# Output projection inside a chunked scan, FFN weights cast from DRAM to DRAM, and a convolution tap on VectorE

**Profile.** How to read it: one execution, slowest core, us unless ns; L and a number is a source line. 1 busy time by engine, 2 the same in 40 slices (tenths; PEclk the granted TensorE clock), 3 DMA queues, 4 the chain that set the end, 5 groups by cost and what they waited for, 6 DMA issues and landing times.

```text
span 3090.4 us, 60483 instructions; the slowest of 8 cores (3073.5 to 3090.4 us)
## 1 busy us (share of the span) xinstructions
PE 2842.1 (92%) x20403; PEld 1863.2 (60%) x20620; DVE 1195.0 (39%) x1877; ACT 1231.0 (40%) x2273; POOL 1122.6 (36%) x1438
## 2 busy tenths in 40 slices
PE   4899999999788789999999996699899999999998
PEld 2444444555477667777777772234576676766765
DVE  4344676666512212566666552012222222222221
ACT  2344334444255445677767662133222221221211
POOL 4777788888523222344444444011000000000000
PEclk9999999999899999999999998799999999999999
DMA  8955555665345443122222225998321121211210
GB/s 159 211 164 156 132 131 134 148 141 147 84 73 97 86 79 70 42 63 63 60 59 63 63 53 121 231 273 266 113 62 35 42 62 42 58 39 42 62 35 28
DMA packets 410745, 308.16 MB, mean 100 GB/s; under 512 B 333776, under 2 KB 342096, under 8 KB 410448
## 3 DMA queue, kind: packets, MB, share of 16 engines
q1 hardware_dynamic: 394320, 268.61, 33.2%
q0 software_dynamic: 16128, 35.69, 7.5%
HBM read 183.15 MB, written 76.02 MB: 84 GB/s over the span
## 4 chain that ended last, share of the span: by engine, by line
PE 75%; DMA 10%; ACT 4%; issue 4%; DVE 4%; POOL 2%; SPq 1%; DVEq 0%; ACTq 0%; POOLq 0%
PE ps L805 19%; PE ps L1156 15%; PE ps L1170 14%; PE ps L886 7%; PE ps L1010 5%; PE ps L906 5%; DMA arena<-arena 4%; PE ps L895 3%; DMA arena<-xin 2%; DMA hb_scr<-arena 2%; DVE arena L1588 1%; DMA arena<-ysT_scr 1%; PE ps L845 1%; PE ps L952 1%; DMA arena<-w_in 1%
## 5 line engine op out<-in xcount | busy, mean ns | idle before, releaser
L805 PE MATMUL ps<-arena 128*128 128x512 bf16 x3019 | 686.8, 382 | 42.1 <-DVE arena L1416 22.3
L805 PEld LDWEIGHTS ps<-arena 128*128 128x128 bf16 x3104 | 300.0, 98 | 388.6 <-issue 51.9
L571 POOL TENSOR_SCALAR st<-st 128x1 f32<-128x1 f32 (+2 forms) x193 | 44.6, 231 | 1181.4 <-ACT arena L1398 868.9
L1156 PE MATMUL ps<-arena 128*128 128x256 bf16 x4096 | 451.3, 273 | 8.2 <-DMA arena<-hb_scr 8.2
L886 PE MATMUL ps<-arena 128*128 128x256 bf16 x3680 | 448.4, 277 | 0.9
L1170 PE MATMUL ps<-arena 128*128 128x512 bf16 x2000 | 439.5, 379 | 2.5
L1156 PEld LDWEIGHTS ps<-arena 128*128 128x128 bf16 x4096 | 401.4, 98 | 59.0 <-issue 8.7
L886 PEld LDWEIGHTS ps<-arena 128*128 128x128 bf16 x3680 | 362.7, 99 | 56.7
L1170 PEld LDWEIGHTS ps<-arena 128*128 128x128 bf16 x2048 | 200.4, 98 | 238.2
L1406 ACT ACTIVATE arena<-ps 128x512 bf16<-128x512 f32 x256 | 152.8, 597 | 471.9 <-PE ps L1156 470.2
L1010 PE MATMUL ps<-arena 128*128 128x512 bf16 x1003 | 245.4, 407 | 57.9 <-DMA arena<-ysT_scr 50.8
(11 more groups left out here) (126 smaller groups left out, 3367.5 us busy)
## 6 DMA issues: line engine op xcount, KB each, us to landing
arena<-xin SPq DMA_DIRECT2D x97, 512.0 KB, 5.0
hnT_scr<-arena SPq DMA_DIRECT2D x33, 512.0 KB, 3.8
arena<-hnT_scr SPq DMA_DIRECT2D x33, 512.0 KB, 3.6
hm_scr<-arena SPq DMA_DIRECT2D x32, 512.0 KB, 8.6
arena<-hm_scr SPq DMA_DIRECT2D x32, 512.0 KB, 5.1
out<-arena SPq DMA_DIRECT2D x32, 512.0 KB, 2.6
arena<-aux SPq DMA_DIRECT2D x65, 128.0 KB, 3.1
arena<-w_in POOLq DMA_DIRECT2D x32, 256.0 KB, 14.6
```

Source lines behind the costliest of these rows:

```text
L805: last = pe.matmul(bank(n % 3), lhsT=hnT[pair(t) % 2][:, kc, j:j + T], rhs=wR[:, kc, c0:c0 + 512], start=(kc == 0), stop=(kc == 7))
L1156: last = pe.matmul(bank(k % 4)[:, j * 256:(j + 1) * 256], lhsT=w1(kc)[:, c0:c0 + T], rhs=hTC[p % 2][:, kc, :], start=(kc == 0), stop=(kc = ...
```

**Old kernel.**

| | us |
|---|---|
| median of 3 runs (3098.75, 3144.3, 3098.93) | 3098.93 |
| the profiled execution | 3091.91 |
| its span, first to last instruction of the slowest core | 3090.4 |
| spans of the eight cores | 3073.5 to 3090.4 |
| PE busy | 2842.1 (92% of the span) |
| DVE, ACT, POOL busy | 1195.0, 1231.0, 1122.6 |

**Task.**

```python
hn = rmsnorm(h, norm1_w)
q, k, v, g, z, xbc, dt_raw = split(hn @ w_in)          # 7184 columns
y_ret = groupnorm(retention(q, k, v)) * ret_norm_w * silu(g)
xbc = silu(causal_conv4(xbc) + conv_b)                 # depthwise, 4 taps
y_ssd = gated_rmsnorm(ssd(xbc, softplus(dt_raw + dt_bias)), z) * ssd_norm_w
h = h + concat([y_ret, y_ssd]) @ w_out                 # 2048 x 1024
u = rmsnorm(h, norm2_w) @ w_ff1                        # 1024 x 4096
h = h + square(relu(u)) @ w_ff2                        # 4096 x 1024
out = rmsnorm(h, final_norm_w)
```

**Modification.**

- Output projection: `project_out(f - 2)` stands in scan tile f from f = 2 on, behind the first two decay groups, in banks 0 and 1. Only tiles 30 and 31 are left behind the scan. It reads ysT where the transpose put it; ysT_scr is gone. h is summed into xo. h_mid, ho_square, ho_root, ho_scale and the SP transfers of these tiles stand in the scan's loops. A unit or gate that uses bank 0 or 1 waits for h_mid (`projected`).
- FFN weights: w1lo has two row blocks instead of four (20 loads instead of 24 in the prefix). The other six of w_ff1 and all of w_ff2 are cast by POOL from DRAM to DRAM (w1_scr, w2_scr) in 56 DMAs, two per scan tile. After the scan six plain loads of 1 MB fill w1hi and eight fill w2.
- Prefix: `conv` does three taps in the 17 prefix pairs. DVE adds the fourth: `tap`, two scalar_tensor_tensor per unit, from xc and the PSUM bank into cs (f32, over sz); conv_out reads cs. state_P stands behind convolution 2 instead of 1. The wO rows are scaled in the last eight prefix pairs, w1lo rows in scan tiles 0 and 1, w1hi rows (six) behind the scan.

The diff, cut to its core:

```diff
-    w1lo = ca([T, 4, D_FF], BF16)
+    w1lo = ca([T, 2, D_FF], BF16)
+    xo = [ca([T, D], F32) for _ in range(2)]
+    hnb = [ca([T, D], BF16) for _ in range(2)]
+    yo = [ca([T, 8, T], BF16) for _ in range(2)]
+    cs = [z_.bitcast(F32) for z_ in sz]
...
             def ys_transpose(f):
                 sp.wait_ge(s("ynb"), f + 1)
                 if f >= 2:
-                    sp.wait_ge(s(f"ys_out{f % 2}"), 16 * (f // 2))
+                    sp.wait_ge(s("wo_ps"), 2 * (f - 1))
...
+            for f in range(2):
+                xo_in(f)
+                yo_in(f)
             for f in range(NF):
+                if f >= 3:
+                    hb_out(f - 3)
+                    xo_in(f - 1)
                 if t + 1 < NT and slot(t) == 0:
                     x_transpose_S(t + 1)
                 if f >= 1:
                     ys_transpose(f - 1)
                 if t + 1 < NT and slot(t) == 1:
                     x_transpose_S(t + 1)
-                if f >= 1:
-                    ys_out(f - 1)
+                if f >= 2:
+                    ho_out(f - 2)
+                    yo_in(f)
                 if f % 2 == 0 and g + 2 < NPAIR:
                     hS_in(g + 2)
...
+            def w_cast(i):
+                if i < 24:
+                    kc, c = 2 + i // 4, (i % 4) * 1024
+                    pool.dma_start(out=w1_d[kc * T:(kc + 1) * T, c:c + 1024], in_=w_ff1[kc * T:(kc + 1) * T, c:c + 1024]).then_inc(s("w_cast"), 16)
+                else:
+                    i -= 24
+                    pool.dma_start(out=w2_d[i * T:(i + 1) * T, :], in_=w_ff2[i * T:(i + 1) * T, :]).then_inc(s("w_cast"), 16)
+            perf = -(-56 // (NF - 2))
...
             for f in range(NF):
+                for i in range(f * perf, min(56, (f + 1) * perf)):
+                    w_cast(i)
                 if t < NT - 1:
                     H_decay(NPP + f, g, j)
...
                     x_rest(t + 1)
+                if f >= 2:
+                    ho_root(f - 2)
...
+            pool.wait_ge(s("w_cast"), 16 * 56)
+            pool.wait_ge(s("y_own_ps"), 2 * NF)
+            for i in range(6):
+                pool.dma_start(out=w1hi[:, i, :], in_=w1_d[(2 + i) * T:(3 + i) * T, :]).then_inc(s(f"w1hi_in{i}"), 16)
             y_rstd(NF - 1)
+            for i in range(8):
+                pool.dma_start(out=w2[:, 4 * i:4 * i + 4, :], in_=w2_d[4 * i * T:(4 * i + 4) * T, :].rearrange("(k p) d -> p k d", p=T)).then_inc(s(f"w2_in{i}"), 16)
...
+            def projected(t, b):
+                if t - NP >= 2:
+                    pe.wait_ge(s("ho"), 2 * (t - NP - 2) + b + 1)
...
             def conv(g, i):
                 if n >= 2:
-                    pe.wait_ge(s("xs"), 2 * n - 2)
+                    left_conv(pe, n - 2)
+                taps = 4 if g >= NPP else 3
...
             def project_out(f, nb):
                 if nb == 0:
-                    pe.wait_ge(s(f"yo_in{f % 3}"), 32 * (f // 3 + 1))
+                    every_other(pe, "yo_in", f)
+                    every_other(pe, "ysT", f)
+                if f < NF - 2:
+                    pe.wait_ge(s("ring"), ringZ(NP + f + 2, nb) + 1)
...
                 unit(g2, 2)
                 conv(g2, 1)
+                unit(g2, 3)
+                conv(g2, 2)
                 if g >= 0:
                     state_P(g)
-                unit(g2, 3)
-                conv(g2, 2)
...
                 decays(t, 0)
                 decays(t, 1)
+                if f >= 2:
+                    project_out(f - 2, 0)
+                    project_out(f - 2, 1)
                 if more:
                     unit(g + 1, 4 * j)
-                if f == NF - 1:
-                    project_out(0, 0)
...
-            for f in range(2, NF):
+            for f in range(NF - 2, NF):
                 project_out(f, 0)
                 project_out(f, 1)
-            pe.wait_ge(s("w1hi"), 4)
+            pe.wait_ge(s("w1lo"), 2)
+            pe.wait_ge(s("w1hi"), 6)
...
+                if f >= 2:
+                    ho_square(f - 2)
                 if t < NT - 1:
                     z_out(t + 1, 0)
...
                     H_cast(f + 1)
+                if f >= 2:
+                    ho_scale(f - 2)
...
+            def tap(g, i):
+                n = units(g) + i
+                dve.wait_ge(s("conv"), n + 1)
+                if n >= 2:
+                    dve.wait_ge(s("xs"), 2 * n - 2)
+                for j in range(2):
+                    b = 2 * i + j
+                    dve.scalar_tensor_tensor(out=cs[n % 2][:, j * 256:(j + 1) * 256], in0=xc[n % 3][:, j, 3:259], scalar=cw[:, b, 3:4],
+                                             in1=bank(2 + 2 * (n % 2))[:, j * 256:(j + 1) * 256], op0=ALU.mult, op1=ALU.add).then_inc(s("tap"), 1)
...
+                if g2 < NPP:
+                    tap(g2, 0)
                 if g >= 0:
                     x_state_P(g, 0)
                     x_state_P(g, 1)
                 if g2 < NPP:
+                    tap(g2, 1)
                     step_w(g2)
+                    tap(g2, 2)
+                    late = NPP // 2
+                    if g2 >= NPP - late:
+                        for i in range(g2 - NPP + late, 16, late):
+                            rows_by(wO[:, i, :], 8 + i, "wO")
                 if g >= 0:
                     H_add(g)
+                if g2 < NPP:
+                    for i in range(3, 6):
+                        tap(g2, i)
...
+                if f >= 2:
+                    h_mid(f - 2)
                 weigh(f, 0)
...
+            y_norm(NF - 1)
+            h_mid(NF - 2)
+            for k in range(6):
+                dve.wait_ge(s(f"w1hi_in{k}"), 16)
+                rows_by(w1hi[:, k, :], 26 + k, "w1hi")
+                if k == 3:
+                    h_mid(NF - 1)
```

More of the change, by code:

```diff
@@ L247, in hn_ready, with left_conv @@
             e.wait_ge(s(f"hnT{t % 2}"), 16 * ((t - TX) // 2 + 1))
+    def left_conv(e, n):
+        if n < units(NPP):
+            e.wait_ge(s("tap"), 2 * n + 2)
+        else:
+            e.wait_ge(s("xs"), 2 * n + 2)
     def every_other(e, name, f):
@@ L464, in xo_in, with ho_out @@
-                sp.dma_start(out=xo[f % 2][:], in_=xin[(NP + f) * T:(NP + f + 1) * T, :]).then_inc(s(f"xo_in{f % 2}"), 16)
+                    every_other(sp, "ho_out", f - 2)
+                    sp.wait_ge(s("hnb"), f - 1)
+                sp.dma_start(out=xo[f % 2][:], in_=xin[(NP + f) * T:(NP + f + 1) * T, :]).then_inc(s(f"xo_in{f % 2}"), 16)
+            def ho_out(f):
+                sp.wait_ge(s("ho"), 2 * f + 2)
+                sp.dma_start(out=hm_d[f * T:(f + 1) * T, :], in_=xo[f % 2][:]).then_inc(s(f"ho_out{f % 2}"), 16)
@@ L711, in _ @@
                 if g >= 0:
-                    for i in range(g * perm, min(24, (g + 1) * perm)):
+                    for i in range(g * perm, min(20, (g + 1) * perm)):
                         w_mid(i)
@@ L902, in conv @@
                 if n >= 2:
-                    pe.wait_ge(s("xs"), 2 * n - 2)
+                    left_conv(pe, n - 2)
+                taps = 4 if g >= NPP else 3
                 for j in range(2):
-                    for tap in range(4):
+                    for tap in range(taps):
                         last = pe.matmul(bank(2 + 2 * (n % 2))[:, j * 256:(j + 1) * 256], lhsT=diag[:, (2 * i + j) * 4 + tap, :], rhs=xc[n % 3][:, j, tap:tap + 256],
-                                         start=(tap == 0), stop=(tap == 3), skip_group_check=True)
+                                         start=(tap == 0), stop=(tap == taps - 1), skip_group_check=True)
                 last.then_inc(s("conv"), 1)
@@ L1273, in unit_out @@
                     act.wait_ge(s("halo_out"), n - 2)
+                    act.wait_ge(s("tap"), 2 * min(n - 2, units(NPP)))
                 act.activation(out=xc[n % 3][:, :, 3:259], in_=hd(bank(i % 2), 2), func=AF.Copy).then_inc(s("ring"), 1)
@@ L1370, in _ @@
                     H_cast(f + 1)
+                if f >= 2:
+                    ho_scale(f - 2)
             y_square(NF - 1)
-            def ho_square(f):
-                act.wait_ge(s("ho"), 2 * f + 2)
-                if f >= 2:
-                    act.wait_ge(s("ho_rstd"), f - 1)
-                    every_other(act, "hb_out", f - 2)
-                act.activation(out=hnb[f % 2][:], in_=ho[f % 2][:], func=AF.Square, scale=D ** -0.5, accum_out=st[:, 32 + f % 2:33 + f % 2]).then_inc(s("ho_sq"), 1)
-            def ho_scale(f):
-                act.wait_ge(s("ho_rstd"), f + 1)
-                act.activation(out=hnb[f % 2][:], in_=ho[f % 2][:], func=AF.Copy, scale=st[:, 34 + f % 2:35 + f % 2]).then_inc(s("hnb"), 1)
-            for f in range(NF):
+            for f in range(NF - 2, NF):
                 ho_square(f)
@@ L1390, in f_square @@
             def f_square(f):
-                if f == 0:
-                    for k in range(2):
-                        act.wait_ge(s(f"hb_out{k}"), 16 * (NF // 2))
                 act.wait_ge(s("h2"), 2 * f + 2)
```

(4 more changed lines are left out.)

200 lines of the change are left out of this document (83 added, 117 removed).

**Forecast.** PE's work bounds scan and FFN; the prefix waits for DVE's product, the projection for DMAs. Prefix -60, scan +178.5 and the FFN 30 us after the scan start it 143 us earlier: 2956 us, range 2920 to 3012.

**After the run.** The kernel now needs 4.0% less time.

The changed kernel takes 2975.06 us (median of 4 runs), the kernel before 3098.84 us beside it: a ratio of 0.9598, 95% interval 0.9577 to 0.962. In some executions of either kernel (3053.89 us among the four) one die shows a lower clock and the time is longer; the ratios leave those out. The prediction was 2956 us, 19 less. The profiled execution's slowest core, core 6, has a span of 2973.5 us.

What follows compares the result with a forecast made beforehand.

Steps and rivals of the forecast that it cites:

- -60 was forecast: Prefix: the tap and later state product, fewer FFN weight loads and shorter waits take 60 us off.
- 20.0 us, the window of such a pair: Prefix: the loop of one pair closes in 20.0 us today; the change brings it to about 17.3, saving 2.7.
- +178.5 forecast: Scan: with the output projection inside, its tiles make the scan 178.5 us longer.
- It delays nothing: Scan, DVE: h_mid in front of weigh costs no time, since weigh's input needs that unit and CB first.
- 30 us forecast: Tail: the FFN starts 30 us after the scan's end; ends 22 and 55.
- I take 8 instead of 3: Tail: the last tile's ysT transpose, running beside 6.3 MB of loads, takes 8 us instead of 3.
- the last one: Tail sign: the FFN starts some 30 us after the last y_own, released by the last scalings.
- only double a transpose, to 6 us: Tail: by the packet-by-packet rule, a second busy queue only doubles a transpose, and the FFN starts 2 us earlier.
- (a): Rival, prefix: taps and products queue up on DVE and the prefix gains nothing; +60, 3016 us; chance 0.12.
- (b): Rival, tail: weights come late, FFN 70 us after the scan; +40, 2996 us; chance 0.10.
- (c): Rival, scan: the projection brings waits of 4.8 us to each of 30 tiles; +143, 3099 us; chance 0.06.
- (d): Rival: slow DRAM casts hold w1hi's load; slower than before from 17.2 us each, 3258 us at 20; chance 0.04.

Runs made afterwards that it cites:

- thin projection: Against the changed kernel, 14 of 16 matmuls left out of each projection half in the 30 tiles projected inside the scan (output not the layer's); 2889.92 us.

**Why the prediction came out as it did.**

**Prefix: the sum right, its parts not.** -60 was forecast, -56.4 measured. A tap operation took 0.476 us where 0.42 was taken, and PE's work in a pair is 16.98 us where 16.9 was worked out. But the steady pair is 18.3 us and not 17.3: PE waits for the tap in front of a later convolution (0.8 us a pair: 14.2 us, 17 times) and for the steps' product (0.5 us), and neither wait was priced. The two pairs that lost their FFN weights went from 49.2 to 36.6 us, not to 34.6. What made up for it was luck: the step "20.0 us, the window of such a pair" took the best pairs of before for all. From 879.90 to 1184.26 us the 16 spacings sum to 304.4 us against 363.3; without those two that is 46.3 us off fourteen pairs, 3.3 each and not 2.7. The waits that went had been longer in most pairs, and the clock of the stage rose from 0.94 to 0.97.

**Scan: right, 10 us too dear.** +178.5 forecast, +168.2 measured. Four tiles of the changed kernel in one window, columns as in the earlier trace rows:

```profile
1500.00:1605.00 105.00, 104.34 (x858) 73.80 (x868) 48.02 (x73) 65.92 (x135) 45.23 (x73) 1.00 0.49 117
```

A tile takes 26.25 us, PE is busy for 104.34 of 105 us, and from 1250 to 1850 us it has no wait at all; 26.5 was taken, which is 7 of the 10 us, and 28 x 6.5 is 182, not 183. That every new wait is covered by the 7 us of projection held, and the thin projection shows by how much: uncover it, and h_mid's place behind step_da costs 60.5 us. "It delays nothing" was true of weigh; the unit, which the prediction named as waiting for h_mid too, is what stands once the cover is thin.

**Casts: as taken, near the low end.** The 32 of w_ff2 land in 4.6 to 7.7 us, 5.2 in the middle (the 24 of w_ff1 in 5.6), where 4.9 was taken:

```profile
DMA to landing us min/median/max: 4.6/5.2/7.7
```

**Tail: the term that was mis-sized.** 30 us forecast, 55 the far end, 58.1 measured; these 28 us are more than the whole miss of 19. Of the term's parts the loads were right: the last w1hi row was to land 23 to 29 us after the scan, it landed by 28.2 (2038.3 - 2010.1), and with the transposes out of the way the tail was 32.3. The step that failed is "I take 8 instead of 3" for the last ys transpose, and with it the FFN input transposes, which the sum left out: 27.0 us on the profiled core, 24.3 to 28.6 over the eight. The 11.1 us of the earlier trace rows came from transposes beside two casts of 256 KB; here fourteen loads of 1 MB keep POOL's queue busy for the whole of the transpose, so all its 1024 packets took turns with weight packets, and so did the load of x ahead of it. The runs show this by the packets and by the times: 27.0 us beside the changed kernel's loads, 19.1 beside shorter packets, 43.5 beside casting loads, 3.3 with its packets ahead of all loads. The forecast saw the six issues in front of y_rstd and priced what they cost POOL (2 us; it took 3.3), not what their packets do to SyncE's queue. Of the signs that the prediction named, the last one failed with it: the FFN came 58 us after y_own, not 30, and a transpose released it, not the scalings.

The Trainium skill, DMA: Bandwidth & Descriptors, section Queues, rings and completion order, has each DMA engine go round between its queues packet by packet. The trace agrees, with 389 packets of one queue against 386 of the other. It does not agree with what the prediction drew from the rule, "only double a transpose, to 6 us": the transpose took nine times 3.02. Equal turns are equal in packets, not in time, and a weight packet held its engine for 0.36 us where one of the transpose takes 0.02. The other rule, the Trainium skill's, SBUF — State Buffer, section SBUF: two separate sides, by which six scalings could hold w2's issues for 7.7 us, shows in the trace at a smaller price: two of the eight issues ran beside a scaling and took 1.77 and 1.52 us where the others took about 0.75, so 1.8 us of the 7.85 for all eight.

**Rivals.** (a) fell: the prefix gained 56 us. (b) came close in time (58 us of 70) but not by its mechanism: the weights were early. (c) fell: no wait of PE from 1250 to 1850 us. (d) fell: 5.2 us a cast, and the scan is as long without them.

**Sum.** Prefix +3.6, scan -10.3, tail +28.1, start +4.6 are +26 on the span of 2947 (2973.5); the median lies 1.6 above the span, where 9 had been added, and so the miss is 19. Errors of both signs cancelled; the tail's alone is larger than the miss.

**What to carry to other kernels.**

When loads are gathered into one place, list the small latency-bound DMAs that run beside them, transposes above all, and count their packets. Where each takes a turn with a packet of the loads, as here, the price is the number of turns times the time of a load's packet, and the same again for what stands ahead on the DMA's own queue; it is not the DMA's own time with some factor. Issue such DMAs first, or do the last one on an engine that is idle: PE transposes of 0.61 us and a copy replaced one of 27 us. And where a new block of work covers the waits around it, note which wait is next; it sets what thinning that work can bring.

**What the runs showed of the hardware that was not expected.**

- A DMA transpose of one tile (1024 packets of 256 B) landed in 3.0 to 3.3 us with no load in motion, in 5.0 to 6.4 issued 0.4 us ahead of fourteen loads of 1 MB, in 24 to 29 with eight of these issued ahead of it, and in 42 to 45 where they read f32 and cast.
- Two queues that both had work ran packet for packet, whatever the length: 389 against 386 beside weight packets of 0.36 us, 948 against 941 at 0.19, 451 against 448 at 0.70.
- SyncE's issue of one transpose took up to 21.14 us beside these loads instead of 1.23.
- Loads with rows of 2 KB instead of 8 ran in packets half as long, not a quarter. That moved delay from one transpose to the next (27.0 to 19.1, 16.5 to 23.0 us) and the tail by nothing.
- Casts of weights from DRAM to DRAM, 56 beside the scan at a DMA share of 0.48, did not lengthen it (809.4 us with, 809.5 without).
